# Experts' gather and scatter as two one-pass products of split operands

**Profile.** The page is one execution under the profiler, slowest core; times in us unless marked ns, Lnnn a source line. Parts: engine busy times, 40 slices in busy tenths (PEclk is TensorE's granted clock), DMA queues, the critical chain, the costliest instruction groups (busy, mean ns, idle before and its releaser), DMA issues.

```text
span 1075.4 us, 14187 instructions
## 1 busy us (share of the span) xinstructions
PE 1009.3 (94%) x5684; PEld 661.4 (62%) x5684; DVE 425.7 (40%) x779; ACT 257.7 (24%) x423; POOL 106.6 (10%) x78
## 2 busy tenths in 40 slices
PE   6999899999999999999999899999976999999994
PEld 5999885599857544344444899589735444444341
DVE  3675663655325221211224676374244122221214
ACT  3544336234311211011111433124201111111110
POOL 5310410130004000000000400040012000000000
PEclk8999999999999999999999999999996999999998
DMA  9936003443609989999979556237382889999960
GB/s 309 355 122 221 22 2 112 159 160 118 235 19 383 374 329 410 421 427 424 425 310 389 191 192 240 79 110 281 122 335 91 325 365 409 422 430 425 428 242 40
DMA packets 63257, 281.02 MB, mean 261 GB/s; under 512 B 5388, under 2 KB 7620, under 8 KB 42724
## 3 DMA queue, kind: packets, MB, share of 16 engines
q1 hardware_dynamic: 60288, 273.72, 64.6%
q10 hardware_dynamic: 2820, 6.40, 1.6%
q0 software_dynamic: 96, 0.14, 0.2%
HBM read 279.20 MB, written 1.05 MB: 261 GB/s over the span
## 4 chain that ended last, share of the span: by engine, by line
PE 83%; DVE 9%; ACT 3%; issue 3%; ACTq 1%; POOL 0%; DVEq 0%; POOLq 0%
PE ps L1631 37%; PE ps L1724 20%; PE ps L1732 11%; PE ps L1744 5%; PE ps L1637 3%; PE ps L2034 2%; DVE ring_low L1502 2%; PE ps L1642 2%; PE ps L2021 2%; ACT arena L881 1%; ACT split L1068 1%; DVE hn L1480 1%; DVE arena L1175 1%; DVE split L1496 1%; DVE arena L1344 1%
## 5 line engine op out<-in xcount | busy, mean ns | idle before, releaser
L1631 PE MATMUL ps<-split 128*128 128x256 f32 x1312 | 240.3, 286 | 4.6 <-DVE ring_low L1502 2.0
L1631 PEld LDWEIGHTS ps<-split 128*128 128x128 f32 x1312 | 204.8, 192 | 7.5 <-DVE ring_low L1502 3.5
L1724 PE MATMUL ps<-ring,hT 128*64 128x512 f32 x640 | 167.6, 592 | 0.0
L1631 PE MATMUL ps<-split,ring_low 128*128 128x256 f32 x496 | 141.4, 285 | 0.0
L1193 DVE TENSOR_TENSOR arena<-arena,ps 128x512 f32<-128x512 f32 x16 | 16.8, 1048 | 293.1 <-PE ps L1724 293.1
L1732 PE MATMUL ps<-ring,arena 128*64 128x512 f32 x512 | 113.4, 595 | 8.4 <-ACT arena L881 8.4
L1502 DVE TENSOR_TENSOR ring_low<-ring,split 128x2048 fp32r<-128x2048 f32 (+1 forms) x41 | 97.1, 2373 | 56.4 <-ACT split L1068 56.4
L1724 PE MATMUL ps<-arena,hT 128*64 128x512 f32 x384 | 111.2, 592 | 0.0
L1724 PEld LDWEIGHTS ps<-ring,hT 128*64 128x64 f32 x640 | 55.1, 137 | 71.2 <-issue 71.0
L1631 PEld LDWEIGHTS ps<-split,ring_low 128*128 128x128 f32 x496 | 95.5, 193 | 0.0
L1068 ACT ACTIVATE split<-ring 128x2048 fp32r<-128x2048 f32 x41 | 78.0, 1910 | 64.8 <-PE ps L1631 56.9
(11 more groups left out here) (267 smaller groups left out, 1068.0 us busy)
## 6 DMA issues: line engine op xcount, KB each, us to landing
ring<-in_moe_w_down SPq DMA_DIRECT2D x64, 1024.0 KB, 10.2
ring<-in_moe_w_up SPq DMA_DIRECT2D x24, 2048.0 KB, 11.8
ring<-in_moe_w_gate SPq DMA_DIRECT2D x32, 1024.0 KB, 13.3
arena<-in_moe_w_gate SPq DMA_DIRECT2D x32, 1024.0 KB, 14.5
ring<-in_xa_w_kv SPq DMA_DIRECT2D x8, 2048.0 KB, 9.4
arena<-in_moe_w_up SPq DMA_DIRECT2D x8, 2048.0 KB, 18.7
ring<-in_ab_w_in SPq DMA_DIRECT2D x6, 2048.0 KB, 18.3
ring<-in_sc_w_in SPq DMA_DIRECT2D x6, 2048.0 KB, 20.0
```

The lines of the kernel that those rows point to most:

```text
L1631: ins = M(dst, a, b, start=i == 0, stop=i == len(pairs) - 1)
L1724: ins = M(b[r, :], xgT[:, k, r], w[j][:, k, :], start=k == 0, stop=k == KD - 1)
```

**Timings so far.**

- time, median of 3 runs: 1076.86 us (1075.72 to 1078.53)
- profiled execution: its own time, its span: 1077.18 us, 1075.4 us
- mean granted TensorE clock: 0.977
- TensorE (PE) busy: 1009.3 us (94%)
- VectorE (DVE), ScalarE (ACT), GpSimd (POOL) busy: 425.7, 257.7, 106.6 us
- moved by DMA: 281.02 MB, mean 261 GB/s
- experts' stage of layer 0, from the first gather to the last addition: about 350 to 588 us
- experts' stage of layer 1: about 830 to 1067 us
- share of the gate and up line (L1724) in the chain that ended last: 20%
- share of the down line (L1732), of the scatter line (L1744): 11%, 5%

**Task.**

```python
def grouped_moe(x, router_w, router_b, w_gate, w_up, w_down):
    ...
    gates = jnp.einsum('tk,tke->te', wts, jax.nn.one_hot(idx, N_EXPERTS, dtype=jnp.float32)).astype(x.dtype)
    y = jnp.zeros_like(xt)
    for e in range(N_EXPERTS):
        hdn = jax.nn.silu(xt @ w_gate[e]) * (xt @ w_up[e])
        y = y + gates[:, e:e + 1] * (hdn @ w_down[e])
    return y.reshape(b, s, d)
...
        h = layer_norm(DEEPNORM_ALPHA * h + y, ln_g[layer, 1], ln_b[layer, 1])
        y = grouped_moe(h, router_w, router_b, moe_w_gate[layer], moe_w_up[layer], moe_w_down[layer])
        h = layer_norm(DEEPNORM_ALPHA * h + y, ln_g[layer, 2], ln_b[layer, 2])
```

**Change tried.**

`hn` is split into `hn_high` (ScalarE, rounded to float32r) and `hn_low` (GpSimd, the rest). The one-hot matrix is kept in float32r for four experts at once, and one gather of 256 columns serves two pairs; PSUM banks 0 to 3 take it. In the scatter the gate is taken out of the one-hot matrix: `outp` is scaled by the slot's gate (`gslot`) while it leaves PSUM, in a high part (ScalarE) and a low part (VectorE), and both are multiplied with a transposed matrix of zeros and ones, `oneT`. The engines' common counters become one semaphore for each kind of product. Since `hn`'s memory is shared with the parts of `outp`, GpSimd computes `h` after the cross-attention from `h` itself with one more operation, and the gains of the last norm are loaded later or elsewhere.

```diff
-            return [("hT", l, s, t, g) for g in range(2)]
+            return [("hT", l, s, t, g) for g in range(2)] + [("hn_split", l, t)] * (s == 1)
...
+                    done(nc.gpsimd.tensor_tensor(hn_low[:, t, :], hn[:, t, :], hn_high[:, t, :].bitcast(F32), ALU.subtract))
...
-                    link(nc.gpsimd.tensor_tensor(h[:, t, :], normed_in(s, t), gain[:, 0, :], ALU.mult))
+                    if s == 1:
+
+                        link(nc.gpsimd.tensor_scalar(h[:, t, :], h[:, t, :], lnm[:, t, 0:1], lnm[:, t, 2:3],
+                                                     ALU.subtract, ALU.mult))
+                        link(nc.gpsimd.tensor_tensor(h[:, t, :], h[:, t, :], gain[:, 0, :], ALU.mult))
...
+                        done(nc.scalar.activation(hn_high[:, t, :], hn[:, t, :], ACTF.Copy))
...
+            def split_gatedT(bank):
+
+                V.tensor_scalar(oneT, ps[:, bank, 0:T], 0.0, None, ALU.is_gt)
+                return V.tensor_reduce(gslot, ps[:, bank, 0:T], AX, ALU.add)
+
+            def low_part(half):
+                c = slice(half * BANK, (half + 1) * BANK)
+                return V.scalar_tensor_tensor(outp_low[:, c], ps[:, O_BANK + half, :], gslot, outp_high[:, c].bitcast(F32),
+                                              ALU.mult, ALU.subtract)
...
-            def gather(half):
-
-                for k in range(4):
-                    c = slice((4 * half + k) * P, (4 * half + k + 1) * P)
-                    ins = chain(ps[:, BK[f"XT{half}"], k * P:(k + 1) * P],
-                                [(hn[:, t, c], onehot[:, t].rearrange("p a b -> p (a b)")) for t in range(NT)])
+            def gather(c):
+
+                for k in range(2):
+                    f = slice((2 * c + k) * P, (2 * c + k + 1) * P)
+                    ins = chain(ps[:, GATHER_BANK[c], k * T:(k + 1) * T],
+                                [(part[:, t, f], onehot[:, t].rearrange("p a b -> p (a b)"))
+                                 for t in range(NT) for part in (hn_high, hn_low)])
...
             def scatter(i):
                 t, half = i // 2, i % 2
-                return M(ps[:, BK[f"Y{i}"], :], gatedT[:, t * P:(t + 1) * P], outp[:, half * BANK:(half + 1) * BANK],
-                         start=True, stop=True)
+                c = slice(half * BANK, (half + 1) * BANK)
+                return chain(ps[:, Y_BANK + i, :], [(oneT[:, t * P:(t + 1) * P], part[:, c]) for part in (outp_high, outp_low)])
...
                     if not first(p):
                         scattered(p - 1)
-                    if not last(p):
-                        gathered(p + 1)
...
+                    if odd and not last(p):
+                        gathered(b + 1)
```

More of the change, by code:

```diff
@@ L423, in trunk_kernel @@
         lnm = carve(NT, 4)
+        taken[0] = at_marks
         at_sc = taken[0]
@@ L520, in last @@
             return p_is(p, PAIRS - 1)
[L522 to L554, removed]
@@ L557, in trunk_kernel, with turn, batch, hidT_bank @@
-        BK = {"G": 0, "U": 1, "XT0": 2, "XT1": 3, "HT": 4, "PT": 5, "O0": 6, "O1": 7,
-              "Y0": 4, "Y1": 5, "Y2": 6, "Y3": 7}
+        def turn(l, p, each=1, i=0):
+            return each * p + (l * PAIRS * each + i + 1)
+        def batch(l, b, each, i):
+            return each * b + (l * BATCHES * each + i + 1)
+        G_BANK, U_BANK, O_BANK, Y_BANK = 0, 1, 6, 4
+        GATHER_BANK = (0, 1, 2, 3)
+        def hidT_bank(odd):
+            return 4 if odd else 2
+        def gatedT_bank(odd):
+            return 5 if odd else 3
@@ L727, in _ @@
                         part = (j % 6) // 2
-                        sp.wait_ge(ex_pe, n_pe(l, ("G", "U", "O1")[part], PAIRS - 2 if j % 6 < 3 else PAIRS - 1))
+                        by = PAIRS - 2 if j % 6 < 3 else PAIRS - 1
+                        sp.wait_ge(*((gate_done, turn(l, by)), (up_done, turn(l, by)), (down_done, turn(l, by, 2, 1)))[part])
                     else:
@@ L824, in _ @@
                     done(nc.gpsimd.tensor_tensor(lnm[:, t, 2:3], lnm[:, t, 3:4], nexp[:], ALU.pow))
+                elif kind == "hn_split":
+                    _, l, t = step
+                    pool.wait_ge(*at(ACT, step))
+                    for g in range(2):
+                        pool.wait_ge(*at(PE, ("hT", l, 1, t, g)))
+                    done(nc.gpsimd.tensor_tensor(hn_low[:, t, :], hn[:, t, :], hn_high[:, t, :].bitcast(F32), ALU.subtract))
                 elif kind == "ln_h":
@@ L888, in experts, with gather_out @@
[L888 to L892, removed]
+                def gather_out(b):
+                    for i, c in enumerate((0, 2)):
+                        act.wait_ge(gather_done, batch(l, b, 4, c))
+                        for k in range(2):
+                            ins = nc.scalar.activation(xgT[:, 2 * c + k, :], ps[:, GATHER_BANK[c], k * T:(k + 1) * T],
+                                                       ACTF.Identity, bias=bias_col(l, 1, 2 * c + k),
+                                                       scale=gain_col(l, 1, 2 * c + k))
+                        ins.then_inc(gathered_act, 1)
@@ new lines, in pair @@
+                def pair(p, odd, b):
+                    act.wait_ge(gate_done, turn(l, p))
+                    if not first(p):
+                        act.wait_ge(hid_out, turn(l, p - 1))
+                    nc.scalar.activation(silu, ps[:, G_BANK, :], ACTF.Silu).then_inc(silu_out, 1)
+                    if odd and not last(p):
+                        gather_out(b + 1)
+                    act.wait_ge(hid_turned, turn(l, p))
+                    nc.scalar.activation(hidT, ps[:, hidT_bank(odd), :].rearrange("p (a b) -> p a b", a=4),
+                                         ACTF.Copy).then_inc(hidT_out, 1)
+                    act.wait_ge(oneT_out, turn(l, p))
+                    for half in range(2):
+                        act.wait_ge(down_done, turn(l, p, 2, half))
+                        nc.scalar.activation(outp_high[:, half * BANK:(half + 1) * BANK], ps[:, O_BANK + half, :],
+                                             ACTF.Copy, scale=gslot).then_inc(high_out, 1)
@@ L893, in experts @@
+                gather_out(0)
+                pair(0, False, 0)
+                with act.Fori(0, BATCHES - 1) as q:
+                    pair(2 * q + 1, True, q)
+                    pair(2 * q + 2, False, q + 1)
+                pair(PAIRS - 1, True, BATCHES - 1)
                 act.wait_ge(rounds_known, l + 1)
@@ L899, in experts @@
                             act.wait_ge(of[l]["pe"], ((b - 1) * PAIRS + p) * 6 + 3)
-                            nc.scalar.activation(silu, ps[:, BK["G"], :], ACTF.Silu).then_inc(of[l]["act"], 1)
+                            nc.scalar.activation(silu, ps[:, G_BANK, :], ACTF.Silu).then_inc(of[l]["act"], 1)
+                    act.wait_ge(of[l]["end"], 1)
+                if l == 0:
+                    act.wait_ge(scatter_done, turn(l, PAIRS - 1, 4, 3))
+                    gains(l, 2)
             def gain_col(l, s, k):
@@ L1099, in _ @@
                         done(nc.scalar.activation(sc, lg, ACTF.Exp))
-                        for t in range(NT):
-                            act.wait_ge(*at(POOL, ("ln_h", l, 1, t)))
-                        gains(l, 2)
+                        if l:
+                            act.wait_ge(*at(PE, ("xs", l, XH - 1)))
+                            gains(l, 2, last_gain, last_in)
                     elif kind == "sc_c":
@@ L1143, in psum, with over_slots @@
                 return ps[:, bank_of[step], :]
[L1145 to L1157, removed]
-                                          gain_col(l, 1, k0 + k), bias_col(l, 1, k0 + k), ALU.mult, ALU.add)
-                return ins
+            def over_slots(v, n):
+                return v.unsqueeze(3).to_broadcast([P, NT, n, SLOTS])
@@ new lines, in build_onehot, with build_gated, gathered_cols @@
+            def build_onehot(e, n):
+                slots = slot_no[:].unsqueeze(1).unsqueeze(1).to_broadcast([P, NT, n, SLOTS])
+                return V.tensor_tensor(onehot[:, :, 0:n, :], slots, over_slots(posm[:, :, bass.ds(e, n)], n), ALU.is_equal)
+            def build_gated(p, odd):
+                mine = onehot[:, :, 2 * odd:2 * odd + 2, :].bitcast(F32)
+                return V.tensor_tensor(gated, mine, over_slots(gates[:, :, bass.ds(2 * p, 2)], 2), ALU.mult)
+            def gathered_cols(l, c):
+                for k in range(2):
+                    ins = V.tensor_scalar(xgT[:, 2 * c + k, :], ps[:, GATHER_BANK[c], k * T:(k + 1) * T],
+                                          gain_col(l, 1, 2 * c + k), bias_col(l, 1, 2 * c + k), ALU.mult, ALU.add)
+                return ins
@@ L1161, in experts, with gather_out @@
+            def split_gatedT(bank):
[5 more added lines that the diff above has]
+                                              ALU.mult, ALU.subtract)
             def experts(l):
-                def gatherT_out(p):
```

(172 more changed lines are left out.)

165 lines of the change are left out of this document (84 added, 81 removed).

**Effect.** The edit saved 1.2% of the run time.

The changed kernel takes 1065.3 us (median of 4 runs, 1062.69 to 1067.53) against 1077.66 us of the kernel before (4 runs, 1075.72 to 1078.53). The ratio is 0.988, with a 95% interval of 0.9858 to 0.9902: 12.4 us faster, a third of the 36 us that were forecast, and outside the range.

A forecast was written before the change was run, and what follows sets the result against it. TensorE and the weight stream were both taken as full, with the stream capping TensorE's saving of 26 us a layer at about 18. Two layers give 36 us off 1077.66 us: 1041 us, range 1028 to 1058.

The forecast's parts named there:

- TensorE's saving per pair: Gather and scatter of the expert stage: cheaper products save TensorE some 3.7 us a pair, 26 us a layer.
- The stream as the new limit: Expert stage: the weight stream, already saturated in the middle, holds TensorE's saving to about 18 of 26 us a layer.
- off the path while the routing runs (they may slow it by 1 us): Routing: added copies and subtractions on ScalarE, VectorE and GpSimd cost at most 1 us; GpSimd's longer update is due later.
- The end of the stage: Last up weights land some 6 us earlier, about 542.5 us; last up product ends 7 us later, near 550, not 568.7.
- The counter-case: Expert stage: TensorE stalls for weights, its granted clock drops, down products lengthen, kernel ends at 1090 us; slower given 0.04.

**Why the prediction was wrong.**

**What decided the outcome.** The products of the gather and the scatter became cheaper as forecast, but two things took most of it back. The one that the forecast did not hold: GpSimd's update of `h`, made longer and later by the change, ran beside the routing, blocked VectorE's operations and began both expert stages late. The routing chain grew from 10.9 to 18.9 us in layer 0 and from 10.8 to 20.1 us in layer 1, 17.3 us together. With nothing but that update of `h` held until the routing is done, the changed kernel took 1047.95 us instead of 1065.3, 17.4 us less. The other, the weight stream, costs as much: with half of it the changed kernel's stretch from the third pair's gate load to the last down load was 8.6 us shorter in layer 0 and 9.4 in layer 1. But the forecast had taken some 8 us a layer off for it, so it explains little of the miss.

**TensorE's saving per pair: right within half a microsecond.** Forecast 3.7 us; measured 3.5 (the scatter 3.7 to 2.1 us, the gather 3.8 us a pair to 3.8 us for two). With half of the stream in both kernels the down loads came 29.2 us apart on average before and 26.0 after, 3.3 us less a pair.

**The stream as the new limit: right in kind and near in size.** Forecast was that a layer keeps 18 of 26 us. The stream stayed at 424 to 428 GB/s with a share of 1.01 while TensorE idled. In the kernel before, halving the stream changed nothing (197.6 us from the third pair's gate load to the last down load either way), in the changed kernel it cut 184.4 to 175.7 us, and 185.1 to 175.7 in layer 1. A DMA share of 1.01 was no limit before, only next to one.

**The step that failed: "off the path while the routing runs (they may slow it by 1 us)".** The prediction counted GpSimd's subtractions and its longer update as free, since `h` is due late. It isn't its result that is on the path, but the time in which it runs. The update began at 340.25 us in layer 0, where that of the kernel before began at 330.06, because GpSimd does the subtractions for `hn_low` of both token tiles first and idles 7.44 us for the input of the second. Its three operations then take 8.6 to 8.7 us a token tile, against 5.3 to 6.1 for two before. So GpSimd worked until 357.6 us instead of 341.4, through the whole routing of layer 0. VectorE operations of 0.17 to 0.20 us that met one of GpSimd's tensor-tensor operations took 2.0 to 2.4 us, and the one-hot matrix 2.71 instead of 0.69. The routing grew by 8.0 and 9.3 us in the two layers, not by 1. The trace of the kernel before held a sign of it: beside GpSimd's update, VectorE's normalisation took 3.94 us, where that of the token tile ahead took 1.41. In the kernel before, the longer update by itself cost 5.1 us (1082.91 us); that the rest of the 17.4 us is its later start is read from the trace, not shown by a run of its own.

The Trainium skill, "SBUF — State Buffer", section "Who interferes with whom", says that VectorE and GpSimd share a port pair under an exclusive lock: a VectorE instruction with two inputs in SBUF, or in a two-port mode, contends with a GpSimd instruction that reads SBUF, and the later one fully blocks. The traces agree in the tensor-tensor rows: the small VectorE operation ends within 0.05 us of GpSimd's, a reduction with one input beside the same GpSimd operation keeps its 0.16 us (at 344.32 us), and an operation that reads PSUM keeps its 0.99 us. They differ for GpSimd's tensor-scalar of 3.78 us: VectorE's two-input operations ran in 0.17 to 0.20 us through most of it, and one issued 0.5 us after its start waited only until 1.2 us after it.

**The end of the stage: mis-sized.** The prediction had the last up product of layer 0 end near 550 us, 7 us behind the last up weights. It ended at 565.97. 10.6 us of that are the late start: the third pair's gate was loaded at 367.92 us, not at 357.36, of which 8.3 us stand ahead of the first gather and 2.2 us in it. For the rest, the prediction let the last up weights release the end, with 7 us of product behind them. In the chain it was the down weights of the seventh pair: the whole product waited until 543.2 us for them, then took 8.78 us instead of 7.1, at a granted clock of 0.79 to 0.87, and 13.73 us of gate and up product followed. From the first gather on, the stages gained 13.0 and 14.3 us in the two layers instead of 18 each. This fits the kernel with the update held, which gained 29.8 us and not 36; no run takes the seventh pair's wait by itself.

**The counter-case** forecast that stalls would lower the clock and make the kernel slower. The granted clock was lower, 0.79 in a 5 us stretch after a stall for weights, at a cost of 1.7 us for that down product, and 0.63 in the 10 us in which the first gather of layer 0 began, behind the longer wait for the routing (mean 0.967 against 0.977). The kernel stayed faster.

**What to carry to other kernels.**

When a change hands work to GpSimd because its result isn't due yet, look at what VectorE does in the same microseconds: a chain of tiny operations can pay nearly the length of a GpSimd operation each time it meets one. Look also at what stands ahead of that work in GpSimd's order, since an operation that waits there moves all that follows. One wait that moves the work under matmuls gave 17.4 us here. When TensorE and the stream are both full, take the saving of one of them as capped by the other, and to size it follow which load the last pairs wait for. A stage that is bound by its stream can still end earlier if it starts earlier: here the first reload waits for the first product.

**What the runs showed of the hardware.**

- VectorE against GpSimd: 2.0 to 2.4 us for operations of 0.17 to 0.20 us while GpSimd runs a tensor-tensor of 128x1024; beside its tensor-scalar of 3.78 us an operation with two inputs waited only until 1.2 us after its start (0.70 instead of 0.20 us).
- VectorE's normalisation of 128x1024, a tensor-scalar from SBUF, is caught too: 3.90 us beside GpSimd's update, 1.39 without it.
- The expert weights streamed at 424 to 428 GB/s for over 100 us, all from HBM.
- Float32r products of 256 columns with one-hot operands cost 118 ns each (32 in 3.8 us), those of 512 columns 246 ns (8 issued from 401.48 to 403.45 us).
- The first gather of layer 0 took 6.04 us in the changed kernel, where a later one took 3.8: its first 20 matmuls came 0.21 us apart, the later ones 0.12 us, with the granted clock at 0.63 in 350 to 360 us. The longer wait ahead of it does not account for all of it: with the update held, behind a routing chain of 10.3 us, it still took 5.53 us.
